# A ring of six weight chunks, retention spread between projections, and expert gather and scatter in rounded halves

**Trace summary.** How to read it: one execution, slowest core, us unless ns; L and a number is a source line. 1 busy time by engine, 2 the same in 40 slices (tenths; PEclk the granted TensorE clock), 3 DMA queues, 4 the chain that set the end, 5 groups by cost and what they waited for, 6 DMA issues and landing times.

```text
span 2382.4 us, 30421 instructions
## 1 busy us (share of the span) xinstructions
PE 2293.2 (96%) x12590; PEld 1841.3 (77%) x12590; DVE 1706.3 (72%) x1769; ACT 1355.1 (57%) x1362; POOL 19.1 (1%) x40
## 2 busy tenths in 40 slices
PE   7989999899899999999999999998998999998998
PEld 7867998787676767667677667675878998887997
DVE  6455554455788888888888888886776775776874
ACT  3433443354577767767676776774455654455663
POOL 2000000000000000000000000000000000000000
PEclk9999999999899999999999999998999999999999
DMA  8534555432699999989898999994333555323552
GB/s 312 193 106 142 187 184 194 146 119 87 251 340 347 335 356 341 376 316 375 318 373 331 362 348 344 350 341 184 124 103 127 178 192 182 135 95 113 189 179 87
DMA packets 99585, 557.94 MB, mean 234 GB/s; under 512 B 8960, under 2 KB 9136, under 8 KB 54128
## 3 DMA queue, kind: packets, MB, share of 16 engines
q1 hardware_dynamic: 96576, 546.41, 63.1%
q0 software_dynamic: 2864, 9.51, 1.2%
HBM read 554.83 MB, written 1.05 MB: 233 GB/s over the span
## 4 chain that ended last, share of the span: by engine, by line
PE 90%; DVE 5%; ACT 3%; issue 1%; DMA 0%; SPq 0%; DVEq 0%; ACTq 0%
PE bank L526 41%; PE bank L626 19%; PE bank L625 19%; ACT w_high L1163 1%; DVE ring_r L1639 1%; PE bank L823 1%; PE bank L837 1%; PE bank L851 1%; DVE arena_r L1930 1%; PE bank L564 1%; PE bank L579 1%; ACT xT_r L1384 1%; PE bank L960 1%; PE bank L980 0%; PE bank L751 0%
## 5 line engine op out<-in xcount | busy, mean ns | idle before, releaser
L1639 DVE TENSOR_TENSOR ring_r<-ring,w_high 128x2048 fp32r<-128x2048 f32 x519 | 1186.2, 2290 | 395.5 <-ACT w_high L1163 394.6
L1163 ACT ACTIVATE w_high<-ring 128x2048 fp32r<-128x2048 f32 x519 | 992.2, 1915 | 452.3 <-PE bank L526 452.2
L626 PE MATMUL bank<-w_high,arena_r 128*96 128x512 f32 (+1 forms) x2088 | 823.5, 394 | 0.0
L526 PE MATMUL bank<-w_high,arena_r 128*96 128x512 f32 (+1 forms) x1736 | 690.7, 398 | 12.1 <-issue 5.2
L625 PE MATMUL bank<-ring_r,arena_r 128*96 128x512 f32 (+1 forms) x1736 | 680.7, 392 | 0.0
L626 PEld LDWEIGHTS bank<-w_high,arena_r 128*96 128x96 f32 (+1 forms) x2088 | 357.7, 171 | 126.1
L526 PE MATMUL bank<-xT_r,w_high 128*128 128x256 f32 x1440 | 407.2, 283 | 13.5 <-DVE arena_r L1930 6.1
L526 PE MATMUL bank<-arena_r,w_high 128*128 128x256 f32 x1440 | 412.9, 287 | 0.0
L526 PE MATMUL bank<-xT_r,ring_r 128*128 128x256 f32 x1440 | 404.9, 281 | 0.0
L526 PEld LDWEIGHTS bank<-w_high,arena_r 128*96 128x96 f32 (+1 forms) x1736 | 291.1, 168 | 125.8 <-issue 17.4
L625 PEld LDWEIGHTS bank<-ring_r,arena_r 128*96 128x96 f32 (+1 forms) x1736 | 291.8, 168 | 106.8 <-issue 1.9
(11 more groups left out here) (288 smaller groups left out, 1503.4 us busy)
## 6 DMA issues: line engine op xcount, KB each, us to landing
ring<-in_moe_up SPq DMA_DIRECT2D x224, 1024.0 KB, 4.9
ring<-in_moe_w_out SPq DMA_DIRECT2D x112, 1024.0 KB, 5.0
ring<-in_w_up SPq DMA_DIRECT2D x44, 1024.0 KB, 4.8
ring<-in_ffn_up SPq DMA_DIRECT2D x22, 1024.0 KB, 4.8
ring<-in_w_down SPq DMA_DIRECT2D x22, 1024.0 KB, 4.9
ring<-in_ret_vg SPq DMA_DIRECT2D x16, 1024.0 KB, 4.9
ring<-in_w_attn SPq DMA_DIRECT2D x12, 1024.0 KB, 5.4
ring<-in_ffn_w_out SPq DMA_DIRECT2D x11, 1024.0 KB, 4.9
```

The lines of the kernel that those rows point to most:

```text
L526: ins = nc.tensor.matmul(*args, **kw)
L626: return nc.tensor.matmul(o, xl, wh, start=False, stop=stop)
L1163: nc.scalar.activation(w_high[:, i % HIGHS, :], ring[:, i % SLOTS * SLOT:(i % SLOTS + 1) * SLOT], ACT.Copy)\
L1639: tt(ring_low[:, at], ring[:, at], w_high[:, i % HIGHS, :].bitcast(F32), ALU.subtract)\
```

**Starting point.**

| what | value |
|---|---|
| time, median of 3 | 2384.32 us (2381.99 to 2385.26) |
| the profiled execution | 2384.14 us, span 2382.4 us, granted clock 0.983 |
| busy PE, PEld, DVE, ACT | 96%, 77%, 72%, 57% |
| chain that ended last | PE 90%, DVE 5%, ACT 3% |
| DMA | 557.94 MB, mean 234 GB/s; 339 to 359 GB/s (busy share 0.91 to 0.96) in the windows of 100 us between 800 and 1600 us |
| a 1 MB transfer, issue to landing | 4.9 us |
| split of one chunk: ACT round, DVE subtract | 1915 ns, 2290 ns |
| PE busy, DVE busy in the window 1000 to 1100 us | 99.85, 85.36 us |
| PE busy, granted clock in 120 to 180 us | 51.16 us of 60, 0.95 |

**Task.**

```python
def retention_mixer(x, w_in, w_out):       # 4 heads, value width 512 a head
    q, k, v, g = jnp.split(x @ w_in, ...)
    ...                                    # o = ((q k^T) * decay) v, per head
    mu = jnp.mean(of, axis=-1, keepdims=True)
    var = jnp.mean(jnp.square(of - mu), axis=-1, keepdims=True)
    o = ((of - mu) * lax.rsqrt(var + LN_EPS)).astype(dt).reshape(b, s, RET_V_WIDTH)
    return (jax.nn.silu(g) * o) @ w_out

def moe_swiglu(x, w_router, w_in, w_out):  # hidden width 3584
    ...                                    # gates: softmax of the best 2 of 8, else 0
    for e in range(N_EXPERTS):
        y = y + gates[:, e:e + 1] * swiglu(xt, w_in[e], w_out[e])
```

**Modification.**

- The ring has 6 chunks instead of 7, and there are 4 high halves instead of 3.
- Retention's scores, values, norm, gating and transposes are placed between the value and gate projections, head by head. Scores and values use the `sums` banks.
- Gather serves two experts in one go, in the second expert's down projection. It multiplies high and low rounded halves of `x_tok`, split once, by the choice matrices of both experts (192 columns). Scatter multiplies by `rows_high` and `rows_low`.
- Two chunks instead of one are split ahead of each norm.
- In `turn_and_tokens` block 0's products come (but for the last row of the second chunk) ahead of block 1's wait and turn.

```diff
-SLOTS = 7
+SLOTS = 6
-HIGHS = 3
+HIGHS = 4
-SCATTER_AT, CHOOSE_AT, GATHER_AT = 1, 2, 4
+SCATTER_AT, TURN_AT, CHOOSE_AT, GATHER_AT = 1, 2, 2, 8
...
                 parts[0] = slot()
                 product(0, 0)
+                parts[1] = slot()
+                fresh[0] = False
+                product(1, 0, range(3))
                 pe.wait_ge(ready, count.next())
                 turn_block(t, 1, four[2:4])
-                parts[1] = slot()
-                fresh[0] = False
-                product(1, 0)
+                product(1, 0, range(3, 4))
...
-            for _ in range(2 * RET_V // HALF):
-                token_tiles()
-            all_taken()
...
+            def ret_beside(j, i):
+                if j == 0:
+                    ret_scores(i - 1)
+                if j == 1 and i == 1:
+                    ret_scores(RET_H - 1)
+                if 1 <= j <= RET_H and i == 2:
+                    ret_values(j - 1)
+
+            for j in range(2 * RET_H):
+                token_tiles(lambda i: ret_beside(j, i))
+                if j > RET_H:
+                    ret_turn(j - RET_H - 1)
...
-            down((og_high, og_low), RET_ROWS)
+            down((og_high, og_low), RET_ROWS, ret_part)
...
-                                last = nc.tensor.matmul(bank[:, q * CAP:(q + 1) * CAP], x_tok[:, b, f * P:(f + 1) * P],
-                                                    choice[:, i, b, :], start=(b == 0), stop=(b == TB - 1))
+                            for t in (tok_high, tok_low):
+                                last = nc.tensor.matmul(bank[:, q * 2 * CAP:(q + 1) * 2 * CAP], t[:, b, f * P:(f + 1) * P],
+                                                        choice[:, b, :, :].rearrange("p i j -> p (i j)"),
+                                                        start=(b == 0 and t is tok_high), stop=(b == TB - 1 and t is tok_low))
...
-                        nc.tensor.matmul(acc[2 * b + h][:], choiceT[0:CAP, i, b, :], rows_e[0:CAP, h * HALF:(h + 1) * HALF],
-                                         start=True, stop=True).then_inc(flow.sum_ready, 1)
+                        nc.tensor.matmul(acc[2 * b + h][:], choiceT[0:CAP, i, b, :], rows_high[0:CAP, cols],
+                                         start=True, stop=False)
+                        nc.tensor.matmul(acc[2 * b + h][:], choiceT[0:CAP, i, b, :], rows_low[0:CAP, cols],
+                                         start=False, stop=True).then_inc(flow.sum_ready, 1)
...
-            highs(SB_IN + 1)
+            highs(SB_IN + 2)
...
-            lows(SB_IN + 1)
+            lows(SB_IN + 2)
...
-                highs(base + LAY_UP + 1)
+                highs(base + LAY_UP + 2)
```

More of the change, by code:

```diff
@@ L599, in turn_and_tokens, with product @@
                 parts = [None, None]
-                def product(part, b):
-                    for kk in range(4):
+                def product(part, b, rows=range(4)):
+                    for kk in rows:
                         k = 4 * part + kk
@@ L703, in _, with ret_scores @@
                 feature_tile()
-            for _ in range(2 * RET_V // HALF):
-                token_tiles()
-            all_taken()
-            first = n["tile"].value
-            for h in range(RET_H):
+            heads_in = n["tile"].value
+            def ret_scores(h):
+                if h == 0:
+                    pe.wait_ge(flow.tile_taken, heads_in)
+                if h >= 2:
+                    pe.wait_ge(ret_p_ready, h - 1)
                 q, k = headT[:, 2 * h:2 * h + 2, :], headT[:, KT + 2 * h:KT + 2 * h + 2, :]
-                bank = open_tile()
+                bank = sums[h % 2]
                 for c in range(2):
@@ L726, in _, with ret_values @@
[L726 to L729, removed]
-            down((og_high, og_low), RET_ROWS)
+                last.then_inc(ret_s_ready, 1)
+            def ret_values(h):
+                pe.wait_ge(ret_p_ready, h + 1)
+                pe.wait_ge(flow.tile_taken, heads_in + TB * (h + 1))
+                if h:
+                    pe.wait_ge(ret_o_taken, TB * h)
+                v = [ret_v[:, b, h * HALF:(h + 1) * HALF] for b in range(TB)]
+                nc.tensor.matmul(sums[2][:], ret_p[:, h, 0:P], v[0], start=True, stop=True)
+                nc.tensor.matmul(sums[3][:], ret_p[:, h, P:S], v[0], start=True, stop=False)
+                nc.tensor.matmul(sums[3][:], ret_p[:, h, S:S + P], v[1], start=False, stop=True).then_inc(ret_o_ready, 1)
@@ new lines, in _, with ret_turn @@
+            ret_turned = []
+            def ret_turn(h):
+                pe.wait_ge(og_ready, TB * (h + 1))
+                transposes(lambda b, d: g_tok[:, b, h * HALF + d * P:h * HALF + (d + 1) * P], 4)
+                ret_turned.append(n["tile"].value)
+            def ret_beside(j, i):
[5 more added lines that the diff above has]
+                    ret_values(j - 1)
@@ L856, in expert @@
                 for g in range(EG):
-                    for _ in range(2):
+                    for up in range(2):
                         bank = open_tile()
@@ L862, in expert @@
                                 k = 4 * part + kk
-                                last = mm3(bank[0:CAP, :], (chosen_high[:, i, k, :], chosen_low[:, i, k, :]), w,
+                                if i == 0 and g == 0 and not up and k % 2 == 0:
+                                    pe.wait_ge(flow.tile_taken, gathered - 3 + k // 2)
+                                last = mm3(bank[0:CAP, :], (chosen_high[:, k, i, :], chosen_low[:, k, i, :]), w,
                                            slice(kk * HALF, (kk + 1) * HALF), k == 0, k == KT - 1)
@@ L870, in expert @@
                         scatter(1 - i, before)
-                    if g == GATHER_AT:
-                        gather(1 - i)
-                        following = n["tile"].value
+                    if g == TURN_AT and i == 0:
+                        turn_choices()
                 acc = open_sums(2)
@@ L880, in expert @@
                         pe.wait_ge(flow.tile_taken, turned[k // 4])
+                    if k == GATHER_AT and i == 1 and follow:
+                        gather()
                     w = slot()
@@ L888, in expert @@
                         k += 1
-                return following, n["sum"].value
+                return n["sum"].value
             assert n["chunk"].value == MOE
-            gather(0)
-            gathered, down_done = n["tile"].value, None
+            pe.wait_ge(tok_split, TB)
+            gather()
+            down_done = None
             for e in range(EXPERTS):
-                gathered, down_done = expert(e % 2, gathered, down_done)
+                down_done = expert(e % 2, down_done, e < EXPERTS - 1)
             scatter((EXPERTS - 1) % 2, down_done)
@@ L904, in _ @@
                 n_main, n, flow = n, Counts("tile", "sum", "chunk", "choice"), crowd
-                gather(0)
-                pe.wait_ge(crowd.tile_taken, n["tile"].value)
+                gather()
                 with pe.Fori(0, (PASSES - 1) * EXPERTS // 2) as turn:
-                    n.enter(turn, choice=2, **PAIR_TURN)
+                    n.enter(turn, choice=1, **PAIR_TURN)
                     for i in range(2):
-                        _, down_done = expert(i, n["tile"].value)
-                        scatter(i, down_done)
+                        scatter(i, expert(i))
                     pe.wait_ge(crowd.sum_taken, n["sum"].value)
@@ L1183, in _ @@
                 n["tile"].next()
-            for j in range(2 * RET_V // HALF):
+            act.preload_act_table(ACT.Sqrt)
+            for j in range(2 * RET_H):
+                h = j - RET_H
+                highs(RET_VG + 2 * j + 3)
+                if 1 <= j <= RET_H:
+                    n["var"].more(TB)
+                    act.wait_ge(var_ready, n["var"].value)
+                    at = j % 2 * TB
+                    nc.scalar.activation(std[:, 4:4 + TB], mean_var[:, at:at + TB, 1], ACT.Sqrt,
+                                         bias=eps[:, 0:1]).then_inc(std_ready, 1)
+                if h == 0:
+                    act.preload_act_table(ACT.Silu)
                 highs(RET_VG + 2 * j + 4)
-                if j == 0:
+                if j == 0 or h > 1:
                     hand_over()
[L1188 to L1201, removed]
+                if h < 0:
+                    copy_tiles(lambda b: ret_v[:, b, j * HALF:(j + 1) * HALF], TB)
+                else:
+                    if h:
+                        act.wait_ge(og_ready, TB * h)
+                    copy_tiles(lambda b: acted[:, b, :], TB, ACT.Silu)
+                if h > 0:
+                    high_tiles(og_high[:, 4 * (h - 1):4 * h, :], 2)
+            highs(RET_OUT + 3)
+            high_tiles(og_high[:, 4 * (RET_H - 1):4 * RET_H, :], 2)
+            highs(FFN_UP + 2)
             n["sum"].more(4)
@@ L1262, in _ @@
             normed_blocks(xT)
+            for b in range(TB):
+                act.wait_ge(x_ready, 2 * TB + b + 1)
```

(112 more changed lines are left out.)

138 lines of the change are left out of this document (58 added, 80 removed).

**Effect.** Change in run time: -2.4%.

The changed kernel takes 2327.23 us (median of 4 runs, 2325.67 to 2329.72) against 2384.79 us before (2381.99 to 2386.17). The ratio is 0.9761, 95% interval 0.9744 to 0.9778: 57.6 us less.

The account below looks back on a forecast made before the run. TensorE, 96% busy with 90% of the chain of waits, was taken to set the end. 16 + 26 + 3 + 8 = 53 us less gives 2331 us, 2333 with uneven transfers; range 2314 to 2356 us.

Parts of the forecast that it names:

- Retention, forecast 16 us: Between last projection and first output product: of 36 us, an estimated 20 us of products and transposes stay, about 16 go.
- Gather and scatter, forecast 26 us: Among the experts: rounded scatter saves 1.2 us per expert, shared gather about 2 us; 26 us over eight experts.
- 3 us at the entry: At the experts' start: the first gather, at reduced clock, gives about 3 us more.
- Four high halves, forecast nothing: Among the experts: the prediction gave the fourth high half no term of its own.
- the 9.1 us from issue to both halves: Weight chunks: about 4.9 + 1.9 + 2.3 = 9.1 us until both halves are ready; six slots give 14 us.
- The ring of six as a risk: Experts: six slots cannot ride over uneven work, TensorE waits some 10 us more per expert, near 2411 us; slower 0.04.
- Two chunks split ahead and block 0's products ahead of the turn, forecast 8 us together: Norms and block 0: chunks split ahead and products filling the wait for block 1 bring 8 us.
- 6 of the 15.1 us of waits for split chunks: Norms: TensorE waits 15.1 us for split chunks, 12 times; 6 us of that is the start.

**Why the prediction was right in its time, and which of its steps were not.**

The forecast was 2333 us (2314 to 2356), the time is 2327.23 us. The main cause of the 57.6 us is TensorE's time in the experts, 43.1 us less from the first gather to the second block. Two things made it: the shared gather with gather and scatter in rounded halves (about 22 us; with these products alone put back to plain float32, gather still shared, the kernel took 2347.2 us, 20 us more), and the fourth high half (17 us). Next come retention with 16.5 us and the early split at stick-breaking.

**Retention, forecast 16 us: right.** TensorE's stage of 36 us, much of it waiting for VectorE's norm, was to shrink to its products. The stretch that holds it went from 236.67 to 220.15 us, and no wait of the retention work is left in it. By the distances between starts, 12.6 us of TensorE's idle time went, the stage's own products fell from 24.4 to 16.9 us (the prediction said 20), and the weight products of the stretch took 3.3 us more. The products fell with the clock: from 178 to 188 us of the kernel before it was granted at half, 1.2 GHz, and from 60 to 560 us of the changed one it was full. With one chunk split ahead and the old order the stretch was 220.34 us, so it owes nothing to those two. No run put the old retention stage back, so this part is read from the traces alone.

**Gather and scatter, forecast 26 us and 3 us at the entry: the mechanism right.** Eight scatters and a shared gather in rounded halves were to cost less TensorE time. A gather for two experts takes 3.56 us, forecast 3.5; scatter 1.95 us, forecast 1.9. For the gather before, the prediction took the length of a row, 3.7 us, where the distance between starts is 3.58. With all changed but the ring and high halves, the early split and the order, the experts took 1018.6 us against 1040.9 before, 22 us less, part of it a gather behind the last expert that nobody needed and that is now left out. The gain of gather comes more from sharing than from rounding: left in plain float32 but shared, it took 5.06 us a pair, where two gathers of one expert took 7.15.

A gather record of 96 float32 columns took 0.112 us and one of 192 rounded columns 0.111 us: between these two the number of columns did not set the time. The Trainium skill, in "TensorE: Matmul & The Clock Gate", section "LDWEIGHTS (loading the stationary operand)", gives the weight load as its columns divided by 1.2, in ns, from which 107 ns for 128 columns is an estimate. The trace agrees with that as the bound, at 111 and 112 ns, since both gathers load 128 columns for each record; that the load is what they wait for was not tested by itself.

**Four high halves, forecast nothing: the step that failed by leaving it out.** The prediction looked at the ring of six only as a risk, by the 9.1 us from issue to both halves, and took no gain from the fourth high half. It was the second largest part among the experts. Going from three to four halves alone took the time from 2348.4 to 2331.6 us, nearly all among the experts. ScalarE's waits for a free half fell from 340 to 111, a pair of experts from 248.35 to 245.29 us, and four waits of TensorE for VectorE, 6.8 us, were gone. The high half was the scarce buffer, and the ring was not. That VectorE, 86 to 89% busy there, had little time to catch up is a reading of the traces, not a test. The weight products of a pair became 2.8 us shorter: 1.4 us of that is the fourth half, and with gather and scatter alone in float32 0.9 us came back.

**The ring of six as a risk: right that it holds.** The transfers among the experts reached 359 GB/s; by the same count, a pair's 84 chunks over its time, they were at 347 before. Taking the seventh chunk away alone, with three high halves, moved the time by 1 us, within the spread. Seven chunks with four halves were not run.

**Two chunks split ahead and block 0's products ahead of the turn, forecast 8 us together: wrong in one half.** Net, the two gave 4.4 us. The early split alone gave 10.9 us, some 9 of them at the stick-breaking start, where a wait of 6.29 us and the half clock behind it went away. The prediction took 6 of the 15.1 us of waits for split chunks to be the start of the kernel, which nothing would shorten. That start is 5.1 us and is still there, and the longest wait, 6.3 us, was this one. The new order alone cost 6.5 us: undone, the kernel took 2320.7 us, and the second block 738.6 instead of 747.1 us. The prediction counted the wait ahead of block 1's turn as free time to fill, and before the change it was at most 0.65 us at this turn. The time behind the turn, 4.09 us until block 1's low half is made, was the longer one, and was already filled by the products that were moved; moved, they leave 2.35 us of it idle. In the first layer the granted clock was half for 3.4 us behind that idle, and the loss there was 4.05 us, against 2.16 in the second.

**What hid the size of the misses.** That the time came out so near is partly luck. 17 us of gain not forecast stood against 6.5 us of loss not forecast and some 7 us less in the entry and the float32 products than forecast. The forecast came out 6 us off, while its terms for the high halves, the experts' products and the order were each off by more than that.

**Two parts depend on each other.** With seven chunks and three halves but the rest of the change kept, the kernel took 2372.6 us, 45 us more. Only 17 us of that is the experts. The rest goes with the early split: without a free high half ScalarE waited 7.88 us for TensorE's last output products at the first norm, and the norm behind it began 9.6 us later. The gain of 10.9 us from the early split was measured with four halves; with three, the same split turns into a loss (2347.4 us with one chunk ahead and the old order, 2372.6 us with two and the new order; the order's 6.5 us are in that).

What stays open: the second block takes 9.7 us more than before, and the order explains 8.5 of them. Of the 1 to 2 us more in each of its mixer outputs, undoing the order left 0.8 and 0.9 us, and undoing the early split too did not bring them fully back; differences this small are near what one trace can show. The exact share of the shared gather was not measured by a run of its own.

**What to carry to other kernels.**

When several engines hand a chunk on, count each kind of buffer by itself, and give the space to the one whose release the producers wait for; here a fourth high half was worth some 17 us, and the 1 MB for it came out of a ring that, tested with three halves, did not miss it. Work moved ahead of a wait is missing behind it: look first which of the two waits it fills now, and which is longer. Splitting ahead of a norm needs a free buffer for the split, or the norm stands behind it in the engine's list.

**What the runs showed of the hardware.**

- With a 128 x 128 stationary operand, a record took 0.111 us at 192 rounded columns, 0.112 us at 96 float32 columns, and 0.158 us at 192 float32 columns (32 records in 5.06 us).
- A plain float32 product of 512 columns in the scatter took 0.77 us (8 in 6.13 us), the two rounded products in its place 0.49 us (16 in 3.90 us).
- At and after TensorE's wait of 6.29 us at the stick-breaking start of the kernel before, the granted clock was at half, 1.2 GHz; at that place of the changed kernel, where the wait is 0.95 us, it stayed at 2.4 GHz. The windows of before, then of after:

```profile
443.00:449.00 6.00, 4.19 (x10) 3.32 (x11) 5.15 (x4) 1.23 (x1) 0.00 (x0) 0.50 0.00 0
```

```profile
427.00:433.00 6.00, 6.00 (x28) 4.88 (x27) 4.42 (x2) 4.71 (x5) 0.00 (x0) 1.00 0.39 135
```

The slow clock comes on top of the wait: the stretch gained 8.4 us, where the wait became 5.3 us shorter. In the second block of the changed kernel an idle time of 2.37 us in the first layer was followed by 3.4 us at 1.2 GHz, and one of 2.35 us in the second layer was not.
